# Keys of two attention heads from one projection tile, with one norm sum

**Trace summary.** The page is one execution under the profiler, slowest core; times in us unless marked ns, Lnnn a source line. Parts: engine busy times, 40 slices in busy tenths (PEclk is TensorE's granted clock), DMA queues, the critical chain, the costliest instruction groups (busy, mean ns, idle before and its releaser), DMA issues.

```text
span 1357.8 us, 17878 instructions
## 1 busy us (share of the span) xinstructions
PE 1288.7 (95%) x6538; PEld 966.7 (71%) x6538; DVE 771.8 (57%) x1572; ACT 609.0 (45%) x1131; POOL 192.1 (14%) x316
## 2 busy tenths in 40 slices
PE   6899899999889999999999999999988999999998
PEld 5546666655558888888888776665655888888887
DVE  5675777778663234354446667787865423434442
ACT  4234656666573223233334455666667322223330
POOL 1234211123440000000000021112344000000000
PEclk9899899999999999999999999999999999999999
DMA  7244111100241222223332311110024122332321
GB/s 215 78 117 87 63 63 32 47 32 1 82 137 57 99 93 93 94 93 108 109 70 86 93 63 63 32 47 32 1 88 132 63 96 91 102 112 83 107 94 62
DMA packets 118568, 109.15 MB, mean 80 GB/s; under 512 B 34512, under 2 KB 101200, under 8 KB 118480
## 3 DMA queue, kind: packets, MB, share of 16 engines
q1 hardware_dynamic: 118480, 107.99, 26.1%
HBM read 100.64 MB, written 7.34 MB: 80 GB/s over the span
## 4 chain that ended last, share of the span: by engine, by line
PE 75%; DVE 9%; ACT 8%; issue 5%; POOL 1%; SPq 1%; DMA 1%; ACTq 0%; DVEq 0%
PE bank L832 20%; PE bank L833 19%; PE bank L834 19%; PE bank L978 3%; PE bank L1146 2%; PE bank L787 2%; DVE w_lo L724 2%; PE bank L1189 2%; PE bank L1173 2%; ACT w_hi L718 1%; PE bank L1002 1%; ACT soft L1477 1%; DVE probs L2039 1%; ACT soft L1479 1%; PE bank L1019 1%
## 5 line engine op out<-in xcount | busy, mean ns | idle before, releaser
L832 PE MATMUL bank<-h_hi,w_hi 128*128 128x512 f32 (+1 forms) x928 | 362.7, 391 | 3.9 <-DVE w_lo L724 2.1
L834 PE MATMUL bank<-h_hi,w_lo 128*128 128x512 f32 (+1 forms) x928 | 353.9, 381 | 0.0
L833 PE MATMUL bank<-h_lo,w_hi 128*128 128x512 f32 (+1 forms) x928 | 353.9, 381 | 0.0
L724 DVE TENSOR_TENSOR w_lo<-raw,w_hi 128x2048 fp32r<-128x2048 f32 (+2 forms) x98 | 187.8, 1918 | 120.2 <-ACT w_hi L718 120.2
L832 PEld LDWEIGHTS bank<-h_hi,w_hi 128*128 128x128 f32 x928 | 177.0, 191 | 50.9 <-issue 12.6
L718 ACT CAST w_hi<-raw 128x2048 fp32r<-128x2048 f32 (+2 forms) x100 | 159.1, 1593 | 112.2 <-PE bank L834 110.1
L834 PEld LDWEIGHTS bank<-h_hi,w_lo 128*128 128x128 f32 x928 | 176.8, 191 | 33.5
L833 PEld LDWEIGHTS bank<-h_lo,w_hi 128*128 128x128 f32 x928 | 177.1, 191 | 33.0 <-issue 2.2
L1661 ACT ACTIVATE gate<-bank,gains 128x512 f32<-128x512 f32 x48 | 33.0, 688 | 166.1 <-PE bank L834 166.1
L2224 POOL TENSOR_SCALAR probs<-probs,stat 128x128 f32<-128x128 f32 (+3 forms) x128 | 75.5, 591 | 151.0 <-DVE stat L1994 144.9
L832 PE MATMUL bank<-br_hi,w_hi 128*128 128x512 f32 x192 | 74.7, 389 | 0.0
(11 more groups left out here) (231 smaller groups left out, 2160.4 us busy)
## 6 DMA issues: line engine op xcount, KB each, us to landing
raw<-in_w_in SPq DMA_DIRECT2D x56, 1024.0 KB, 5.0
raw<-in_w_branch SPq DMA_DIRECT2D x12, 1024.0 KB, 5.1
raw<-in_w_out SPq DMA_DIRECT2D x8, 1024.0 KB, 5.0
bias<-bias_dram SPq DMA_DIRECT2D x16, 256.0 KB, 3.0
bias<-bias_dram SPq DMA_DIRECT2D x16, 192.0 KB, 2.5
x_sb<-in_x SPq DMA_DIRECT2D x4, 512.0 KB, 4.5
bias_dram<-bias_out SPq DMA_DIRECT2D x8, 256.0 KB, 2.9
raw<-in_w_in SPq DMA_DIRECT2D x4, 512.0 KB, 4.6
```

Of the source, the lines that this page charges most:

```text
L724: e.tensor_tensor(w_lo[:, s % RING, a:b], raw[:, s % RAW, a:b], w_hi[:, s % RING, a:b].bitcast(F32), ALU.subtract).then_inc(*lo_signal(nam ...
L832: pe.matmul(out_ap, lh, rh, start=start and i == 0, stop=False)
L833: pe.matmul(out_ap, lh, rl, start=False, stop=False)
L834: mm = pe.matmul(out_ap, ll, rh, start=False, stop=stop and i == n - 1)
```

**Starting point.**

| what | value |
|---|---|
| time, median of 3 (lowest to highest) | 1355.99 us (1354.79 to 1357.29) |
| the profiled execution: its time, its span | 1359.52 us, 1357.8 us |
| granted TensorE clock, mean | 0.991 |
| PE busy | 1288.7 us, 95% |
| PE weight loads busy | 966.7 us, 71% |
| VectorE busy | 771.8 us, 57% |
| ScalarE busy | 609.0 us, 45% |
| GpSimd busy | 192.1 us, 14% |
| latent softmax of layer 0, first logits | 283.5 us |
| latent softmax of layer 1, first logits | 925.1 us |

**Task.**

```python
q_b = (rms_norm(c_q, q_norm_g) @ w_uq).reshape(B, S, MLA_HEADS, MLA_NOPE + MLA_ROPE)
kv_b = (rms_norm(c_kv, kv_norm_g) @ w_ukv).reshape(B, S, MLA_HEADS, MLA_NOPE + MLA_V)
k_nope, v_b = kv_b[..., :MLA_NOPE], kv_b[..., MLA_NOPE:]
k_b = jnp.concatenate([k_nope, jnp.broadcast_to(k_pe[:, :, None, :], (B, S, MLA_HEADS, MLA_ROPE))], axis=-1)
q_b = rms_norm(q_b, mla_q_g)
k_b = rms_norm(k_b, mla_k_g)
# then rope on the last 32 components of q_b and k_b, causal softmax attention
```

**Modification.** One projection tile kp{p} holds the plain parts of the keys of heads 2p and 2p+1, in rows 0 to 63 and 64 to 127. The slab of w_ukv is loaded with the keys of all heads first, then the values. ScalarE squares the whole tile; GpSimd adds the squares of the rotary part, kept in k_pe_sq in rows 0 to 31 and 64 to 95 with zeros elsewhere; one matmul with the matrix per_head gives both heads' sums, each in its 64 rows, and one inverse root serves both heads. The rotated key is kept twice, in rows 0 to 63 and 64 to 127. The ring of finished keys has four places (before: two). The tile for heads h+2 and h+3 is projected at t = 0 of an even head h and summed at t = 2; the scaled keys are made at t = 0 and t = 1 of the odd head after it. For the first pair, the sum comes behind the last values product of the branch before.

```diff
-        k_head = place("k_head", [P, 2, S], F32, sa_q_at + 4 * tile_bytes)[0]
+        kp_sq = place("kp_sq", [P, S], F32, sa_q_at + 3 * tile_bytes)[0]
+        k_head = place("k_head", [P, K_RING, S], F32, sa_q_at + 4 * tile_bytes)[0]
...
-                    return [(slot[:, 0:HEADS * P], w_ukv[l])]
+                    src = w_ukv[l].rearrange("p (h n) -> p h n", h=HEADS)
+                    v = slot[:, 0:HEADS * P].rearrange("p (c h n) -> p c h n", c=2, h=HEADS)
+                    return [(v[:, c, :, :], src[:, :, c * HD:c * HD + HD]) for c in range(2)]
...
-                e.wait_ge(*dense.at(f"kh{HEADS - 1}"))
+                e.wait_ge(*dense.at(f"qh{HEADS - 1}"))
...
         def s_bank(u):
-            return bank[2 + u % S_RING] if u < N_MLA else bank[(u - N_MLA) % 4]
+            return bank[3 - u % S_RING] if u < N_MLA else bank[(u - N_MLA) % 4]
...
-                def prep_k(h):
+                def prep_k(p):
...
-                    b = tile_bank(f"kh{h}")
-                    three(b[0:NOPE, :], [(ukv[0][:, h, 0:NOPE], ukv[1][:, h, 0:NOPE], ckv_hi[:, :], ckv_lo[:, :])]
-                          ).then_inc(*dense.tick(f"kh{h}"))
+                    b = tile_bank(f"kp{p}")
+                    two = slice(2 * p * NOPE, (2 * p + 2) * NOPE)
+                    three(b[:, :], [(ukv[0][:, two], ukv[1][:, two], ckv_hi[:, :], ckv_lo[:, :])]
+                          ).then_inc(*dense.tick(f"kp{p}"))
...
                 def norm_q(h):
                     pe.wait_ge(*act_evac.at(f"qh{h}sq"))
+                    if h >= 2:
+                        pe.wait_ge(*act_evac.at(f"qh{h - 1}ln" if h % 2 else f"kp{h // 2}ln"))
...
-                def norm_k(h):
-                    pe.wait_ge(*act_evac.at(f"kh{h}sq"))
-                    pe.wait_ge(*act_evac.at(f"qh{h}ln"))
-                    norm(f"kh{h}", ones, k_sq, k=QK)
+                def norm_k(p):
+                    pe.wait_ge(*pool_work.at(f"kp{p}sq"))
+                    pe.wait_ge(*act_evac.at(f"qh{2 * p - 1 if p else 0}ln"))
+                    norm(f"kp{p}", per_head, kp_sq)
...
-                    if i == STEPS + 1:
-                        norm_k(0)
                     if i >= 2:
                         pv_of(i - 2)
+                    if i == STEPS + 1:
+                        norm_k(0)
...
-                    if h + 1 < HEADS:
-                        if t == 0:
-                            prep_k(h + 1)
-                        if t == 2 and h + 2 < HEADS:
-                            prep_q(h + 2)
+                    if h % 2 == 0 and t == 0 and h + 2 < HEADS:
+                        prep_k(h // 2 + 1)
+                    if t == 2 and h + 2 < HEADS:
+                        prep_q(h + 2)
...
-                        if t == 1:
-                            norm_k(h + 1)
+                    if h % 2 == 0 and t == 2 and h + 2 < HEADS:
+                        norm_k(h // 2 + 1)
...
ScalarE
-                e.activation(k_sq[64:96, :], dbank("k_pe")[64:96, :], ACT.Square).then_inc(*act_evac.tick("k_pe"))
+                e.activation(k_pe_sq[0:32, :], dbank("k_pe")[64:96, :], ACT.Square).then_inc(*act_evac.tick("k_pe low"))
+                e.activation(k_pe_sq[64:96, :], dbank("k_pe")[64:96, :], ACT.Square).then_inc(*act_evac.tick("k_pe"))
...
-                    if i and t == 0 and h + 1 < HEADS:
-                        sq_k(h + 1)
                     exp_of(i)
...
-                            sq_k(1)
-                        if t == 1:
-                            rs_k(h + 1)
+                        if h % 2 == 0 and t == 0:
+                            sq_k(h // 2 + 1)
+                        if t == 2:
                             sq_q(h + 2)
+                        if h % 2 == 0 and t == 2:
+                            rs_k(h // 2 + 1)
...
VectorE
+                        e.wait_ge(*dve_evac.at("kr"))
+                        e.tensor_copy(k_rope[0:64, :], k_rope[64:P, :]).then_inc(*dve_evac.tick("kr low"))
...
+                head_k(1)
...
-                        if t == 2:
-                            head_k(h + 1)
+                    if h % 2 and h + 1 < HEADS and t < 2:
+                        head_k(h + 1 + t)
...
GpSimd
+                def squares_k(p):
+                    e.wait_ge(*act_evac.at(f"kp{p}sq"))
+                    e.tensor_tensor(kp_sq[:, :], kp_sq[:, :], k_pe_sq[:, :], ALU.add).then_inc(*pool_work.tick(f"kp{p}sq"))
...
+                squares_k(0)
                 rope_k(0)
+                rope_k(1)
...
-                        if br == "mla" and h + 1 < HEADS and t == 2:
+                        if br == "mla" and h + 2 < HEADS and h % 2 == 0 and t == 1:
                             e.wait_ge(*probs_normed.at(i - 1))
-                            rope_k(h + 1)
+                            squares_k(h // 2 + 1)
+                        if br == "mla" and h + 1 < HEADS and h % 2 and t < 2:
+                            e.wait_ge(*probs_normed.at(i - 1))
+                            rope_k(h + 1 + t)
```

More of the change, by code:

```diff
@@ L156 @@
         "sa_q1b": (20, 23), "sa_k0a": (23, 26), "sa_k0b": (26, 29), "sa_k1a": (29, 32)}
-N_GAINS = 7
+N_GAINS = 8
+K_RING = 4
 class Signal:
@@ L236, in build @@
         k_rope = sb("k_rope", [P, S])
-        k_sq = sb("k_sq", [P, S])
+        k_pe_sq = sb("k_pe_sq", [P, S])
         gains = sb("gains", [P, DEPTH, N_GAINS + 3 * KT])
@@ L415, in build @@
                        + ["sa_q0", "sa_q1", "sa_k0", "sa_k1"] + FILL
-                       + ["qh0"] + [f"{a}{h + d}" for h in range(HEADS) for a, d in (("kh", 1), ("qh", 1)) if h + d < HEADS])
+                       + ["qh0", "qh1"] + [t for p in range(1, HEADS // 2) for t in (f"kp{p}", f"qh{2 * p}", f"qh{2 * p + 1}")])
         for n in range(3):
@@ L426, in dbank @@
         def dbank(tile):
-            if tile in ("ix_q1", "kh0"):
+            if tile in ("ix_q1", "kp0"):
                 return bank[2]
@@ L435, in reader @@
                 return act_evac, tile
+            if tile.startswith("kp"):
+                return dve_evac, f"kh{2 * int(tile[2]) + 1}"
             if tile.startswith("g"):
@@ L626, in load_gains @@
                     rope_column(e, gains_in, 4, mla_k_g)
+                    column(e, gains_in, 7, slice(HD, P), mla_k_g[:, 0:NOPE])
                     for ll in range(DEPTH):
@@ L685, in last_use @@
             if name == "ukv":
-                return dense, (f"kh{HEADS - 1}",)
+                return dense, (f"kp{HEADS // 2 - 1}",)
             if name.startswith("up"):
@@ L817, in tile_bank @@
                         return dbank(tile)
-                    if tile == "kh0":
+                    if tile == "kp0":
                         pe.wait_ge(*stick_prob.at(N_STICK - 3))
@@ L1034, in _ @@
                 uq = [w[:, SLAB_NO["uq"] % RING, 0:16 * P].rearrange("p (c h n) -> p c h n", c=2, h=HEADS) for w in (w_hi, w_lo)]
-                ukv = [w[:, SLAB_NO["ukv"] % RING, 0:HEADS * P].rearrange("p (h n) -> p h n", h=HEADS) for w in (w_hi, w_lo)]
+                ukv = [w[:, SLAB_NO["ukv"] % RING, 0:HEADS * P] for w in (w_hi, w_lo)]
                 def values_b(s):
@@ L1043, in values_b @@
                         pe.wait_ge(*stick_prob.at(N_STICK - 1))
-                    three(b[:, :], [(ckv_hi[:, q], ckv_lo[:, q], ukv[0][:, :, NOPE:P], ukv[1][:, :, NOPE:P])]
+                    three(b[:, :], [(ckv_hi[:, q], ckv_lo[:, q], ukv[0][:, HEADS * NOPE:], ukv[1][:, HEADS * NOPE:])]
                           ).then_inc(*dense.tick(f"v_b{s}"))
@@ L1053, in prep_q @@
                           ).then_inc(*dense.tick(f"qh{h}"))
-                def prep_k(h):
-                    if h == 0:
+                def prep_k(p):
+                    if p == 0:
                         use("ukv")
-                    b = tile_bank(f"kh{h}")
-                    three(b[0:NOPE, :], [(ukv[0][:, h, 0:NOPE], ukv[1][:, h, 0:NOPE], ckv_hi[:, :], ckv_lo[:, :])]
-                          ).then_inc(*dense.tick(f"kh{h}"))
+                    b = tile_bank(f"kp{p}")
+                    two = slice(2 * p * NOPE, (2 * p + 2) * NOPE)
+                    three(b[:, :], [(ukv[0][:, two], ukv[1][:, two], ckv_hi[:, :], ckv_lo[:, :])]
+                          ).then_inc(*dense.tick(f"kp{p}"))
                 def norm_q(h):
                     pe.wait_ge(*act_evac.at(f"qh{h}sq"))
+                    if h >= 2:
+                        pe.wait_ge(*act_evac.at(f"qh{h - 1}ln" if h % 2 else f"kp{h // 2}ln"))
                     norm(f"qh{h}", first_qk, q_sq if h else soft[0])
-                def norm_k(h):
-                    pe.wait_ge(*act_evac.at(f"kh{h}sq"))
-                    pe.wait_ge(*act_evac.at(f"qh{h}ln"))
-                    norm(f"kh{h}", ones, k_sq, k=QK)
+                def norm_k(p):
+                    pe.wait_ge(*pool_work.at(f"kp{p}sq"))
+                    pe.wait_ge(*act_evac.at(f"qh{2 * p - 1 if p else 0}ln"))
+                    norm(f"kp{p}", per_head, kp_sq)
```

(105 more changed lines are left out.)

**Estimate beforehand.** TensorE was taken to bound the latent softmax, with VectorE next. The terms 12.6 + 5 - 3 - 1 - 1 gave 12.6 us less, 1343.4 us, 8 times in 10 between 1336.5 and 1350.5.

**Effect.** Run time went up by 1.2%.

The changed kernel took 1371.55 us (median of 4 runs, 1370.63 to 1372.17), the kernel before 1355.39 us (1354.68 to 1357.29): the ratio is 1.0121, with a 95% interval of 1.0108 to 1.0133. The change makes the kernel 1.2% slower. The profiled executions took 1371.29 us (span 1369.4) and 1359.52 us (span 1357.8).

What follows compares the result with a forecast made beforehand.

Steps and rivals of the forecast that it cites:

- TensorE bounds the stage, and what is saved there shortens it: Latent softmax: TensorE busy 18.78 of 19.5 us for two heads; savings there shorten the stage until VectorE, 16.12, bounds.
- Four projections and four norm sums a layer, 1.58 us each pair, 12.6 us in all: Latent softmax: TensorE work removed with half the key tiles, 1.58 us eight times over two layers, 12.6 us saved.
- 3 us off for waits on VectorE: Latent softmax: 3 us of saving lost, as a pair would take some 17.2 us with VectorE busy 16.1.
- 5 us of waits for squares saved, mostly at the start of the stage: Key norm sums: later sums hide most of TensorE's 3.9 us a layer waiting for ScalarE's squares; 2.5 us a layer saved.
- 0.5 us a layer at the start of the stage, 0.5 us in the stage before: Costs: GpSimd's addition before the first norm sum; second rotated-key copy and extra rotary square earlier; about 0.5 us a layer each.
- The way to a slower time that was named: Latent softmax: late GpSimd work and scaled keys crowding VectorE cost 16 us, giving 1359 us; slower by over 0.2%: 0.04.
- TensorE stands 2 us at each of eight tiles: Latent softmax: TensorE's wait from late GpSimd work and crowded VectorE, 16 us against 12.6 saved; slower by over 0.2%: 0.04.

**Why the prediction was wrong.**

The prediction was 1343.4 us, 12.6 us faster; the measured time was 16 us slower (1371.55 against 1355.39 us). The main cause is a late release of a PSUM bank. Projections take turns in two banks, so the projection of an odd head's query (heads 3, 5 and 7) has to wait until VectorE has scaled the second key out of the shared tile two places back, and that scaling stood at the end of VectorE's unit just ahead. TensorE waited there six times, 3.2 us on average, 19.3 us in two layers. With the first key scaled at t = 3 (the last of the four units of a head) of the even head, moving the second scaling from t = 1 to t = 0 of the odd head took the kernel from 1.0126 to 1.0003 times the time of before; with both scalings at t = 3 of the even head it was 1.0009. Of what that move by one unit took off the two stages, 8.5 and 6.9 us, the shorter waits are 4.9 us each, and nearly all the rest is TensorE's busy time for the same matmuls at a higher granted clock: 65.64 against 62.02 us in layer 0, at 0.93 and 1.00.

The 13.5 us that the traces of the kernels before and after place are made up so: TensorE is busy 8.8 us less in the two stages, waits 19.3 us for the late scalings, is idle 1.1 us more for other reasons, and 1.9 us more pass ahead of the second stage. The other 2.7 us of the 16.2 are not placed.

Point by point:

- "TensorE bounds the stage, and what is saved there shortens it." TensorE did bound it before, busy 68.04 of 72.2 us in layer 0. This was taken as a property of the stage, where it is one of the order of work: after the change TensorE was busy 63.01 of 77.4 us.
- "Four projections and four norm sums a layer, 1.58 us each pair, 12.6 us in all." The prices of one hold in the kernel after, 0.23 us a matmul and 0.86 us a norm sum. The sum was 6.3 us a layer; TensorE's busy time fell by 5.0 us in layer 0 (68.04 to 63.01 us, both at a mean clock of 0.98) and by 3.8 us in layer 1 (68.22 to 64.46 us, clock 0.98 and 0.96). With the second scaling one unit earlier it was 6.0 and 6.3 us less than before, but at a clock of 1.00.
- "3 us off for waits on VectorE." This is the step that failed. It was a guess from loads (17.2 us of TensorE against 16.1 us of VectorE for two heads), while the diff held the wait in plain sight: which tile stands two places back, who reads it last, and in which unit. By loads VectorE was free, 15.60 of 20 us. The term was 19.3 us, and it alone turns the forecast of 12.6 us less into 3.7 us more.
- "5 us of waits for squares saved, mostly at the start of the stage." Not seen, and the rows were misread: of the 3.9 us in layer 0 only 1.35 us stood at the start, the rest ahead of the norm sums of four later keys. The low granted clock at the start (0.86 in the first 7.5 us) did go, to 1.00, but another fall came behind the first long wait (0.59 from 301 to 305 us). The 3.9 us of waits for ScalarE's squares in layer 0 gave way to 1.4 us for GpSimd's addition, 1.1 us for the shared norm bank, 1.1 us for exponentials and 0.9 us for a copy of the values.
- "0.5 us a layer at the start of the stage, 0.5 us in the stage before." Both were larger, 1.7 us in place of 1.0 where it can be measured: from the first query's norm sum to the first logits layer 1 took 8.0 us before (917.17 to 925.15) and 8.7 us after (921.54 to 930.26), and the stretch from the end of the first latent softmax to that norm sum took 561.5 and 562.5 us.
- The way to a slower time that was named, GpSimd and crowded scalings, put TensorE's waits at 16 us, near the 19.3 measured, and the time at 1359 us, 12.6 below the measured one. It named the scaled keys that TensorE did wait for, but for their number, where it was the place of one in the order, and GpSimd was not the cause: with the addition left out of a kernel that lacks the late release the time fell by about 5.6 us only, and with one scaling taken out of the odd head alone the kernel stayed at 1.0126. "TensorE stands 2 us at each of eight tiles" was written down, but all slower times together had a chance of 0.04, although nothing in the rows spoke against them.

Can the saving arrive? With both keys scaled at t = 3 of the even head and the first rotary part with them the kernel took 1352.64 us, 0.9983 of before (0.9971 to 0.9995), a gain of 2.3 us. The stages gain 4 us each, and the new opening and the work in the stage ahead take 1.8 us back ahead of the second one; ahead of the first the scatter hides it. Of what still waits there, 2.6 us in layer 0 are for ScalarE's squares of queries and 1.7 us for GpSimd's addition; without the addition the kernel took 0.9942 of before. What would bring in the rest was not tried, and why it does not arrive is open beyond these waits.

**What to carry to other kernels.**

When a change merges two tiles into one, write down for every ring (here two PSUM banks) which tile stands ahead in it, who reads that tile last and at which place in the reader's order; half as many tiles also means that each is held until its slower reader is done. A reader on an engine with free time can still be late, since it stands behind other work in program order; moving it one unit earlier cost nothing and was worth 1.2% here. A wait can cost more than its length: here the granted clock was as low as 0.59 for 4 us behind one of 3.6 us. Price the dependence from the order of both engines, not from their busy shares.

**What the runs showed of the hardware.**

VectorE's product of two SBUF tensors (the query's rotary product, 64x512 in float32) takes 0.69 us alone and up to 1.66 us where GpSimd runs a tensor_tensor that reads SBUF. At the start of layer 1 of the changed kernel:

```profile
924.67 1.27 POOL L2234 TENSOR_TENSOR kp_sq<-kp_sq,k_pe_sq 128x512 f32<-128x512 f32 x1 [1.95 <-ACT kp_sq L1467]
924.86 1.63 DVE L1883 TENSOR_TENSOR q_head<-q_head,cos_sin 64x512 f32<-64x512 f32 x1
```

The product ends 0.55 us behind GpSimd's end; with 1.36 us at 318.34 us it ends 0.55 us behind GpSimd's rotary product (317.88 to 319.15 us) too. The same 0.55 us stands at all five long products between 270 and 350 us and at the start of layer 1, whatever the overlap, so the product waits for the other rather than running slowly. The key's scaling, which reads its tile from PSUM, took 0.76 us beside a rotary product of GpSimd (at 321.82 us) and 0.74 us without one (at 319.73 us). With the addition left out and the rotary part moved all 16 products took 689 to 691 ns.

The Trainium skill, page "SBUF — State Buffer", section "SBUF: two separate sides", says that a VectorE instruction with two SBUF inputs and a GpSimd instruction that reads SBUF take an exclusive lock on a shared pair of ports, so that the later one blocks until the other ends. This case's trace agrees, with the 0.69 against 1.63 us above. Where the GpSimd work moved away from the product, the times of the kernels with late release did not differ measurably (1.0129 and 1.0121); with the release mended, it went from 1.0009 to 0.9983. How much of that step is the lock is not shown: in layer 0 the granted clock also rose, from 0.98 to 1.00, while in layer 1, at 1.00 in both, the stage went from 69.9 to 68.3 us.

The granted clock of TensorE fell behind some of its long waits, though not behind all. The lower level is 0.50, that is 1.2 GHz. In the kernel with only the first key scaled early, where TensorE was busy 1.56 of the 4 us ahead:

```profile
298.00:302.00 4.00, 1.56 (x4) 1.27 (x5) 3.37 (x9) 1.24 (x4) 2.12 (x3) 0.69 0.00 0
302.00:306.00 4.00, 4.00 (x12) 2.38 (x11) 0.69 (x1) 0.60 (x1) 0.00 (x0) 0.50 0.00 0
```

With the second scaling one unit earlier the clock was 1.00 in both stages, and the layer's matmuls kept TensorE busy 62.02 us in place of 65.64.

The addition of 128x512 took GpSimd 1.27 us, as long as its rotary product of 64x512 elements, 1.27 us: half as many partitions save nothing there.
